# Half 1's memory attention behind half 0's router scores, later decoding of the second eight indices, and eight value slots inside the last query tile

**Profiler page.** One profiled execution on the slowest core, in us unless ns is written; L12 is line 12 of the kernel. 1 busy time (PEld: TensorE's weight loads), 2 busy tenths in 40 slices (PEclk: granted clock), 3 DMA queues, 4 the chain that ended last, 5 costly groups with the idle time before them and its releaser, 6 DMA issues.

```text
span 2240.4 us, 22280 instructions
## 1 busy us (share of the span) xinstructions
PE 1902.8 (85%) x6587; PEld 1124.7 (50%) x6587; DVE 1294.2 (58%) x2172; ACT 590.0 (26%) x1059; POOL 714.2 (32%) x621
## 2 busy tenths in 40 slices
PE   7999999999999999979997777777777777777777
PEld 6888787777778777644332222222222222222222
DVE  5545556777756553777345664665565466556444
ACT  4544435555544343111111111111111111111101
POOL 1000000101000000536455554554454555455542
PEclk9999999999989999999999999999999999999999
DMA  7566743444435655899999999999999999999998
GB/s 270 169 194 191 221 135 102 122 114 120 121 123 181 227 181 200 332 411 354 408 413 422 422 421 422 422 422 422 422 421 422 422 422 422 422 422 421 421 422 332
DMA packets 160383, 700.83 MB, mean 313 GB/s; under 512 B 15520, under 2 KB 19648, under 8 KB 94032
## 3 DMA queue, kind: packets, MB, share of 16 engines
q0 software_dynamic: 74144, 537.32, 58.0%
q1 hardware_dynamic: 85616, 161.89, 23.3%
q10 hardware_dynamic: 576, 1.05, 0.1%
HBM read 698.11 MB, written 2.10 MB: 313 GB/s over the span
## 4 chain that ended last, share of the span: by engine, by line
PE 44%; DMA 40%; DVE 5%; issue 5%; POOL 2%; ACT 2%; SPq 1%; POOLq 0%; DVEq 0%; ACTq 0%
DMA v_ring<-in_peer_v_dram,idx_v 30%; PE banks L1179 10%; PE banks L730 9%; PE banks L732 8%; PE banks L731 8%; DMA big<-in_peer_u_dram,idx_u 8%; PE banks L848 2%; DVE product L2190 2%; PE banks L710 1%; PE banks L1148 1%; POOL big L593 1%; DMA wraw<-in_w_xkv_dram 1%; POOL v_ring L602 1%; PE banks L832 1%; PE banks L1073 1%
## 5 line engine op out<-in xcount | busy, mean ns | idle before, releaser
L1179 PE MATMUL banks<-v_ring,kxT 128*128 128x512 f32 x1920 | 887.5, 606 | 274.7 <-DMA v_ring<-in_peer_v_dram,idx_v 271.4
L2190 DVE SCALAR_TENSOR_TENSOR product<-big,xn 128x2048 f32<-128x2048 f32 x256 | 586.7, 2292 | 416.4 <-DMA big<-in_peer_u_dram,idx_u 409.8
L1179 PEld LDWEIGHTS banks<-v_ring,kxT 128*128 128x128 f32 x1920 | 348.3, 190 | 812.0 <-ACT kxT L1623 393.5
L593 POOL DMA_INDIRECT big<-in_peer_u_dram,idx_u x256 | 358.3, 1400 | 204.2 <-DVE product L2190 106.0
L1717 DVE TENSOR_TENSOR ws<-wraw,ws 128x1024 fp32r<-128x1024 f32 (+1 forms) x248 | 295.0, 1194 | 219.0 <-ACT ws L1297 216.7
L602 POOL DMA_INDIRECT v_ring<-in_peer_v_dram,idx_v x240 | 285.6, 1190 | 418.7 <-PE banks L1179 377.7
L1623 ACT ACTIVATE kxT<-ident,ga 128x128 f32<-128x128 f32 x240 | 95.7, 401 | 962.2 <-PE banks L1179 962.2
L1297 ACT ACTIVATE ws<-wraw 128x1024 fp32r<-128x1024 f32 (+1 forms) x248 | 254.9, 1032 | 260.5 <-PE banks L732 209.2
L730 PE MATMUL banks<-ws,xr 128*128 128x512 f32 x736 | 295.6, 402 | 6.4 <-DVE ws L1717 2.4
L732 PE MATMUL banks<-ws,xr 128*128 128x512 f32 x736 | 287.9, 391 | 0.0
L731 PE MATMUL banks<-ws,xr 128*128 128x512 f32 x736 | 287.4, 390 | 0.0
(11 more groups left out here) (280 smaller groups left out, 1518.1 us busy)
## 6 DMA issues: line engine op xcount, KB each, us to landing
wraw<-in_w_in_dram SPq DMA_DIRECT2D x152, 512.0 KB, 3.6
wraw<-in_w_out_dram SPq DMA_DIRECT2D x32, 512.0 KB, 4.1
wq<-in_peer_wq_dram SPq DMA_DIRECT2D x21, 512.0 KB, 13.9
wraw<-in_w_xkv_dram SPq DMA_DIRECT2D x16, 512.0 KB, 7.9
wraw<-in_w_branch_da_dram SPq DMA_DIRECT2D x16, 512.0 KB, 3.6
wraw<-in_w_branch_nsa_dram SPq DMA_DIRECT2D x16, 512.0 KB, 3.7
wraw<-in_w_xq_dram SPq DMA_DIRECT2D x8, 512.0 KB, 3.7
wb<-in_peer_wq_dram SPq DMA_DIRECT2D x8, 512.0 KB, 7.0
```

What stands on the lines that cost most here:

```text
L593: nc.gpsimd.indirect_dma_start(u_ring[:, r, :], None, peer_u[0], bass.IndirectOffsetOnAxis(ap=idx_u[par][:, j:j + 1], axis=0)).then_inc(u_ ...
L1179: last = nc.tensor.matmul(V_BANKS[c][n], diag[:, r, :], v_ring[:, r, n * NW:(n + 1) * NW], start=(first and j == 0), stop=(final and j == ...
L2190: V.scalar_tensor_tensor(out=product, in0=u_ring[:, r, :], scalar=1.0, in1=xn3[:, par, :], op0=ALU.mult, op1=ALU.mult, accum_out=dots[:, p ...
```

**Timings so far.**

| | before |
|---|---|
| time, median of three | 2242.55 us (2241.31 to 2243.84) |
| the profiled execution's own time | 2242.45 us |
| its span in the trace | 2240.4 us |
| busy share of TensorE / VectorE / ScalarE / GpSimd | 85% / 58% / 26% / 32% |
| moved by DMA | 700.83 MB, of which the gathers (queue 0) 537.32 MB |
| rate in the slices from 1120 us on | 422 GB/s nearly throughout, DMA busy 0.9 or more |
| one piece of the router's weights (peer_wq) | 512 KB |

**Computes.**

```python
def memory_cross_attention(hn, memn, wq, wkv, wo):        # 4 heads of 128, memory of 256 rows
    q = (hn @ wq).reshape(B, S, X_HEADS, X_DH)
    kv = (memn @ wkv).reshape(B, M, 2, X_HEADS, X_DH)
    p = softmax(einsum('bshd,bmhd->bhsm', q, kv[:, :, 0]) * X_DH ** -0.5)
    o = einsum('bhsm,bmhd->bshd', p, kv[:, :, 1])
    return o.reshape(B, S, X_HEADS * X_DH) @ wo

def peer_ffn(xn, wq, keys1, keys2, U, V):                  # for each half of 128 tokens
    q = (xc @ wq).reshape(B, C, PEER_HEADS, PEER_DQ)       # 8 heads of 256 columns
    s1, s2 = q[..., :half] @ keys1.T, q[..., half:] @ keys2.T
    v1, i1 = top_k(s1, 16); v2, i2 = top_k(s2, 16)
    cand = v1[..., :, None] + v2[..., None, :]             # 16 x 16 pairs
    sc, ci = top_k(cand, 16)
    e = i1[ci // 16] * 128 + i2[ci % 16]                   # 16 of 16,384 experts
    g = softmax(sc)
    a = gelu(einsum('bchkd,bcd->bchk', U[e], xc))          # rows of 2048
    return einsum('bchk,bchkd->bcd', g * a, V[e])

h = h + mixed_attention_branches(rms_norm(h, norm_mix_g))
h = h + memory_cross_attention(rms_norm(h, norm_x_g), rms_norm(mem, norm_mem_g), w_xq, w_xkv, w_xo)
h = h + peer_ffn(rms_norm(h, norm_ffn_g), peer_wq, peer_keys1, peer_keys2, peer_u, peer_v)
return rms_norm(h, norm_final_g)
```

**Modification.**

- On TensorE, half 1's XT, XV, the transposes of its attention output and its four w_xo passes (4 to 7) move from between half 0's passes to behind half 0's h0 scores. Head 1's query pieces are done for each half by itself, three of them for half 0 between these steps. Half 1's attention output is scaled on ScalarE (x_out) and no longer on VectorE, and banks and buffers change to suit.
- SyncE's loads of weight pieces 8 to 10 wait as before for the last attention output and for both groups of its transposes.
- On VectorE the decoding of the first eight indices stays ahead; half 1's mean comes behind dot 0 and the second eight indices behind dot 1. The first route has scratch space of its own. GpSimd issues eight gathers of peer_u with the first eight indices, where it were four.
- ScalarE does query tile 2 ahead of the softmax of unit 2.
- In the last query tile a value slot of unit 0 follows every one of the eight pieces, where three followed the last three pieces and one the transposes. The gathers of peer_v for slots 4 to 7 stand between those of peer_u for unit 2.

The diff, cut to its core:

```diff
@@ -88,9 +88,9 @@
...
 G_OT = G_ATT
-G_MIX, G_X2, G_QX, G_OX, G_X3 = (G_OT + n for n in (8, 16, 24, 26, 28))
-G_H0T, G_H0S = (G_X3 + 4, G_X3 + 10), (G_X3 + 5, G_X3 + 11)
-G_H1T, G_H1S = G_X3 + 12, G_X3 + 13
+G_MIX, G_X2, G_QX = (G_OT + n for n in (8, 16, 24))
+G_OX, G_X3, G_H0T, G_H0S = ((G_QX + n, G_QX + m) for n, m in ((2, 9), (3, 10), (7, 14), (8, 15)))
+G_H1T, G_H1S = G_QX + 16, G_QX + 17
 GQ = G_H1S + 1 - 4
...
...
...
@@ -489,8 +491,8 @@
...
                 raw_piece(g)
-            for b in range(2):
-                sp.wait_ge(tp_ready[b], (G_OX + b) // 2 + 1)
+            for n in G_OX:
+                sp.wait_ge(tp_ready[n % 2], n // 2 + 1)
             raw_piece(2 * HP + 2)
@@ -649,26 +651,31 @@
...
             rsqrt(3, 1)
+            for j in range(RING, 8):
+                fetch_u(0, j, 0)
             pool.wait_ge(idx_ready, 1)
             keep_indices(0, 0)
-            for j in range(RING, 10):
+            for j in range(8, 12):
                 fetch_u(0, j, 0)
...
                 fetch_v(0, j, 0)
-            for j in range(10, PK):
+            for j in range(12, PK):
                 fetch_u(0, j, 0)
...
             pool.wait_ge(idx_ready, 3)
-            for j in range(U_LEAD):
+            for j in range(RING):
                 fetch_u(2, j, 0)
-            ahead = U_LEAD
-            for j in range(RING, PK):
+                fetch_v(0, RING + j, 0)
+            for j in range(RING, 2 * RING):
+                fetch_u(2, j, 0)
+            ahead = 2 * RING
+            for j in range(2 * RING, PK):
                 fetch_v(0, j, 0)
-                if (j - RING) % 3 != 2:
+                if j % 2 == 0:
                     fetch_u(2, ahead, 0)
@@ -1041,7 +1048,7 @@
...
             def XV(v):
-                hp, a, bank = v % 2, at[1][:, v % 2, :], B[5 if v == 1 else 7]
+                hp, a, bank = v % 2, x_at[v % 2], B[5 if v == 1 else 7]
                 values(48 + v, [(bank[:, m * P:(m + 1) * P],
@@ -1049,25 +1056,29 @@
...
                 pe.wait_ge(ev_done, 48 + 2 * c + 2 + 1)
-                transposes(G_OX + c, [(ox[:, c, t * P:(t + 1) * P], t * P) for t in range(X_H)])
+                transposes(G_OX[c], [(ox[:, c, t * P:(t + 1) * P], t * P) for t in range(X_H)])
 
...
                 c, n = p // X_H, p % X_H
-                dst = B[4 + p % 2 if c == 0 else p]
+                dst = B[XO_BANK[p]]
                 for k in ks:
...
                         if n == 0:
-                            evacuated(G_OX + c)
+                            evacuated(G_OX[c])
                         if p == 1:
                             pe.wait_ge(ev_done, 48 + 2 + 1)
-                        elif 2 <= p < 6:
+                        elif p in (2, 3):
                             pe.wait_ge(xo_free, p - 1)
+                        elif p == 4:
+                            pe.wait_ge(at_ready, 48 + X_H + 1)
+                        elif p == 5:
+                            pe.wait_ge(ev_done, 48 + X_H + 1)
                         elif p == 6:
-                            pe.wait_ge(at_ready, 48 + X_H + 1)
+                            pe.wait_ge(exp_done, 48 + X_H + LAG)
                         elif p == 7:
-                            pe.wait_ge(ev_done, 48 + X_H + 1)
+                            pe.wait_ge(act_steps, 8)
                     if c == 0 and k % KS == 0:
@@ -1078,13 +1089,13 @@
...
                 pe.wait_ge(xn_done, N_X3 + 4 * c + q + 1)
-                transposes(G_X3 + 6 * c + q, [(xn3[:, c, (4 * q + t) * P:(4 * q + t + 1) * P], t * P) for t in range(4)])
+                transposes(G_X3[c] + q, [(xn3[:, c, (4 * q + t) * P:(4 * q + t + 1) * P], t * P) for t in range(4)])
 
...
                     pe.wait_ge(wq_landed[raw_slot(n)], 16)
-                evacuated(G_X3 + 6 * c + n)
+                evacuated(G_X3[c] + n)
                 if n == 0:
@@ -1106,20 +1117,21 @@
...
                                             start=True, stop=True)
-                last.then_inc(tp_ready[1], 1)
-
-            def h1_piece(n):
+                last.then_inc(tp_ready[G_H0S[c] % 2], 1)
+
+            def h1_piece(n, c):
 
                 g = HP + n
-                pe.wait_ge(wq_landed[raw_slot(g)], 16)
+                if c == 0:
+                    pe.wait_ge(wq_landed[raw_slot(g)], 16)
                 if n == 0:
-                    pe.wait_ge(xo_free, 6)
-                for c in range(C):
-                    for k in range(HK):
-                        kk = n * HK + k
-                        last = nc.tensor.matmul(B[4 + c][:, 0:HW], xf[:, kk, c * P:(c + 1) * P], head_wide(raw_pieces[raw_slot(g)])[:, k, :],
-                                                start=(kk == 0), stop=(kk == KT - 1))
-                last.then_inc(wq_used, 1)
+                    pe.wait_ge(xo_free, 3 + c)
+                for k in range(HK):
+                    kk = n * HK + k
+                    last = nc.tensor.matmul(B[4 + c][:, 0:HW], xf[:, kk, c * P:(c + 1) * P], head_wide(raw_pieces[raw_slot(g)])[:, k, :],
+                                            start=(kk == 0), stop=(kk == KT - 1))
+                if c == 1:
+                    last.then_inc(wq_used, 1)
 
@@ -1190,57 +1202,55 @@
...
             xq_piece(WR + 3, 1)
-            XT(0)
+            XT(0), XT(1), XV(0)
             qx_transposes(1)
-            XT(1), XV(0), XV(1)
+            XV(1)
             evacuated(G_QX + 1)
...
                 pe.wait_ge(acc_free[c], T_XQ + 2)
-            XS(2), XS(3)
+            XS(2)
             ox_transposes(0)
-            xo_pass(0)
-            XT(2)
-            xo_pass(1, range(0, 2))
-            XT(3), XV(2)
-            xo_pass(1, range(2, 4))
-            XV(3)
+            XS(3)
+            xo_pass(0), xo_pass(1)
             x3_transposes(0, 0)
             xo_pass(2)
-            ox_transposes(1)
             x3_transposes(1, 0)
...
             h0_piece(2, 0), h0_piece(3, 0)
-            xo_pass(4, range(0, 1))
+            XT(2)
             h0_transposes(0)
-            xo_pass(4, range(1, 2))
+            XT(3)
             h0_scores(0)
-            xo_pass(4, range(2, 4)), xo_pass(5), xo_pass(6)
-            x3_transposes(0, 1)
-            xo_pass(7)
-            x3_transposes(1, 1)
-            x3_transposes(2, 1)
+            XV(2)
+            h1_piece(0, 0)
+            XV(3)
+            h1_piece(1, 0)
+            ox_transposes(1)
+            h1_piece(2, 0)
+            xo_pass(4), xo_pass(5), xo_pass(6), xo_pass(7)
+            for q in range(3):
+                x3_transposes(q, 1)
+            h1_piece(3, 0)
             h0_piece(0, 1), h0_piece(1, 1)
             x3_transposes(3, 1)
-            h0_piece(2, 1), h0_piece(3, 1), h1_piece(0)
+            h0_piece(2, 1), h0_piece(3, 1), h1_piece(0, 1), h1_piece(1, 1)
             h0_transposes(1)
-            h1_piece(1)
+            h1_piece(2, 1)
             h0_scores(1)
-            h1_piece(2), h1_piece(3), raw_tile_piece(1, 0)
+            h1_piece(3, 1), raw_tile_piece(1, 0)
             h1_transposes()
...
                     raw_tile_piece(i, n)
-                    if i == N_PQ - 1 and n >= PIECES - 3:
-                        v_slot(0, 0, n - PIECES + 3, first=True)
+                    if i == N_PQ - 1:
+                        v_slot(0, 0, n, first=True)
                 for c in range(C):
                     tile_transposes(i, c)
-                if i == N_PQ - 1:
-                    v_slot(0, 0, 3)
                 tile_scores(i)
@@ -1249,7 +1259,7 @@
...
 
-            v_step(0, 0, skip=RING)
+            v_step(0, 0, skip=PIECES)
 
@@ -1526,10 +1536,10 @@
...
             def ox_T(c):
-                evac(G_OX + c, oxT[:, :, c * P:(c + 1) * P], four(G_OX + c))
+                evac(G_OX[c], oxT[:, :, c * P:(c + 1) * P], four(G_OX[c]))
 
             def x3_T(q, c):
-                n = G_X3 + 6 * c + q
+                n = G_X3[c] + q
                 evac(n, xf[:, 4 * q:4 * q + 4, c * P:(c + 1) * P], four(n))
@@ -1544,17 +1554,14 @@
...
             x_exps(2), x_exps(3)
-            copy_pt(50, 2, 4, 1)
-            copy_pt(51, 3, 4, 1)
             x3_T(0, 0)
             h_square(0, 0)
-            ox_T(1)
             x3_T(1, 0)
...
             h_square(2, 0)
+            h_square(3, 0)
             x3_T(3, 0)
-            h_square(3, 0)
 
@@ -1588,19 +1595,31 @@
...
             def h0_T(c):
-                evac(G_H0T[c], qpT[:, 0:2, c * P:(c + 1) * P], B[2][:, 0:2 * P].rearrange("p (t s) -> p t s", t=2))
+                evac(G_H0T[c], qpT[:, 0:2, c * P:(c + 1) * P], B[2 + G_H0T[c] % 2][:, 0:2 * P].rearrange("p (t s) -> p t s", t=2))
+
+            def x_out(v):
+
+                act.wait_ge(pv_ready, 48 + v + 1 + LAG)
+                act.wait_ge(rec_ready, v - 1)
+                for m in range(2):
+                    last = A(ox[:, 1, (2 * (v % 2) + m) * P:(2 * (v % 2) + m + 1) * P], B[7][:, m * P:(m + 1) * P], ACT.Copy,
```

(76 more changed lines are left out.)

**Forecast.** The end moves by DMA idle time filled or opened before about 930 us, when gathers fill the engines, not by TensorE. Three holes sum to 0 - 2 - 4 = -6 us: 2236.5 us, range 2229 to 2243.

**Effect.** About level: a run takes 0.25% less time than it did.

The changed kernel takes 2235.57 us (median of 12 runs, 2234.85 to 2239.62) against 2241.99 us (12 runs of the kernel before beside it). The ratio is 0.9975, with a 95% interval of 0.9967 to 0.9983: faster by 5.6 us, between 3.8 and 7.4. (The two medians alone lie 6.4 us apart; the ratio and its interval are estimated over all runs.) The forecast was 2236.5 us.

The account below looks back on a forecast made before the run.

Parts of the forecast that it names:

- The first hole: DMA idle between 870 and 904 us; first gather 3.5 us earlier, later weight pieces give back 3.7 us; net about 0.
- the second hole: DMA idle at 920 to 930 us, 4 us; later decoding and four more early gathers were to take 2.
- The third hole: DMA idle at 1060 to 1070 us, 5 us; eight value slots and no TensorE wait near 1000 take 4.
- The strongest way to the other side: Value gathers 4 to 7 land late, TensorE stalls in last tile, third hole stays, first grows: 2245 us; slower 0.08.

**Why the prediction was nearly right in sum, and which terms were not.**

**What bounds the kernel: right, and the cause of the gain.** The forecast was that the end moves by the DMA engines' idle time before they are full for good, and not by TensorE. Before and after, 700.8 MB are moved, at 422 GB/s from 1160 to 2180 us. DMA idle time between 870 and 1160 us fell from 34.8 to 27.8 us, 2.63 MB more were moved by 1160 us (6.2 us at 422 GB/s), and the span fell from 2240.4 to 2234.0 us. In the traces of eight kernels (before, after, and six in which parts of the change were taken out or moved) the bytes moved by 1160 us give the span within 0.7 us, and the idle time within 2.3. The change gains 5.6 us (ratio 0.9975, 0.9967 to 0.9983) because it closes two holes in the DMA's work, one at 920 to 930 us (4.0 us to 0) and one at 1060 to 1070 us (5.0 to 0.2 us over the 20 us from 1060), and opens the first by 2.3 us: 2.3 - 4.0 - 4.8 = -6.5 us. The forecast had 0 - 2 - 4 = -6.

**The first hole, 870 to 910 us: mis-sized.** The forecast was 0, from a first gather 3.5 us earlier and three weight pieces that load later and cost 3.7. The first gather came 4.9 us earlier (899.63 against 904.55). Still the hole grew from 24.5 to 26.8 us, since the pieces leave 880 to 890 empty (a share of 0.01 where it was 0.40). Putting off those loads alone in the kernel before opened this hole by 4.7 us.

**Moved transfers are not lost: this was missed.** The forecast booked the 3.7 us of the pieces as a loss of their own, and the second hole as a matter of decoding and early gathers alone. But with only the loads put off the time stayed (ratio 0.9998, 0.9989 to 1.0007): the second hole shrank from 4.0 to 1.7 us, with 1.27 MB of weights moved in it where it had been 0.49, and the idle time between 1050 and 1070 went from 5.4 to 2.7. Weight pieces from SyncE and gathers from GpSimd fill each other's gaps. The Trainium skill states in "DMA: Bandwidth & Descriptors", section "Issuing engines are not separate DMA queues", that DMAs of all issuing engines end on the same 16 DMA engines and interleave. The trace agrees: 0.78 MB more of weights, 1.8 us at 422 GB/s, ran in a hole that the gathers had left.

**The second hole, 920 to 930 us: direction right, size and reason off.** The forecast took 2 of 4 us and credited the later decoding and the four extra early gathers. All 4.0 us went. With the decoding put back ahead of the dots, 1.6 us returned and the kernel was not measurably slower (0.9978 against 0.9975). The late weight pieces fill the larger share (2.3 us when they were put off alone), the decoding the smaller. The first and second hole together gave 28.5 - 26.8 = 1.7 us, where 2 had been forecast, because the two misses cancel, and that is luck. Measured without the last tile's part, the change gained 2.0 us, in an interval that just reaches nothing (ratio 0.9991, 0.9982 to 1.0).

**The third hole, 1060 to 1070 us: right in size, one of its two reasons wrong.** The forecast was 4 of 5 us, from eight value slots inside the last tile and from TensorE no longer waiting 9 us near 1000. The hole closed by 4.8 us, and the last tile's part (eight slots, the new order of the gathers, query tile 2 ahead of a softmax) put alone into the kernel before gained 4.5 us (ratio 0.998, 0.9971 to 0.9989). But TensorE's wait did not go. Query tile 2's evacuation no longer stands behind a softmax, yet the first value slot now stands 9.30 us behind the weights of unit 0, which VectorE forms behind dot 7 of unit 1; the forecast followed ScalarE's order and not the operand that the moved slots need. With those weights formed six dots earlier the slot ran 9.1 us earlier, the last tile ended 3.3 us earlier, and the ratio was 0.9961 (0.9948 to 0.9975), some 3 us better, though the interval overlaps that of the changed kernel. In the traces of the five kernels with eight slots the end of the last tile (1058.29 to 1067.97) and the span (2231.0 to 2241.9) move nearly one to one. So this wait probably had a price, by way of the gathers that it holds back: 1.2 MB more were moved by 1160 us with the earlier weights, at a nearly unchanged idle time (27.1 us).

The forecast also left out two things that bear on this hole. One is the order of the gathers: with the eight slots kept and the old order put back, the ratio was 0.9994 (0.9984 to 1.0004), and 1.3 MB less were moved between 1060 and 1090 us. The other is a load of 1.05 MB that waits for the last weight piece. It went out at 1058.37 instead of 1043.42 and all of it moved between 1060 and 1070 us, where the gathers went from 1.76 to 3.14 MB; so of the 2.4 MB that filled the hole the load was 1.05, and before, it had run at 1040 to 1060 us, where the engines were busy anyway. GpSimd's own wait behind TensorE even grew, from 7.67 to 8.86 us; it stood less early. Between 1001 us and the start of that wait it had issued 17 gathers before (by 1053.6) and 24 after (by 1063.3): 7 more, 7.3 MB, in 9.7 us in which 422 GB/s move 4.1 MB. That this surplus, with the load, kept the DMA engines busy while it stood is worked out from these counts and was not tried by itself.

**The strongest way to the other side did not come.** It needed value gather 4 to land late. In the changed kernel it is issued at 1024.82 and its slot at 1037.58 has no wait; issued at 1032.65, in the old order, it cost TensorE 0.68 us.

**What stays open.** The times of the kernel with the tile's part alone spread from 2232.99 to 2243.89 us, more than a change of this size. Its profiled execution was the longest, with unit 0's weights formed 5.1 us later than in the changed kernel (1012.79 against 1007.73) and its last tile 6.4 us later; whether this is what parts its long executions from its short ones stays open, as only this one was traced. The gain of 3 us from the earlier weights rests on five runs and on a comparison across intervals that overlap. No run delays the last tile and leaves all else as it was.

**What to carry to other kernels.**

Where a long last part runs the DMA engines full, price a change by the bytes that are moved ahead of it; the DMA's idle time, hole by hole, shows where they are lost, but is the rougher sum (2.3 us against 0.7 here). A transfer that is put off costs nothing if a later hole takes it in. Ask for each hole what is in flight when the issuing engine begins to wait, and not only how long it waits. When work is moved earlier, follow every operand it reads: it may only swap one wait for another, as the value slots did.

**What the runs showed of the hardware.**

After each of the longer waits here TensorE's granted clock was lower for a while, and the next step paid for it. The windows of the changed kernel and of the one with the weights formed earlier, in that order, for the same stretch:

```profile
1000.00:1010.00 10.00, 1.52 (x2) 0.84 (x3) 9.67 (x17) 1.68 (x6) 4.02 (x2) 0.57 1.01 382
```

```profile
1000.00:1010.00 10.00, 10.00 (x25) 4.45 (x24) 9.62 (x11) 0.56 (x3) 5.50 (x3) 1.00 1.00 391
```

A mean of 0.57 lies close to the lower of the two levels (1.2 of 2.4 GHz): the first window is mostly the 9.30 us of idle time, and in the second TensorE worked throughout, after an idle time of 1.54 us. A value slot takes 3.60 us at the full clock. It took 5.22 us behind 9.30 us of idle time, 6.53 behind 11.07, and 6.51 behind only 4.25, but 3.67 behind 1.54. So a wait of 4.25 us cost TensorE 2.9 us more, and the length of the wait does not order the cost: the mean granted clock over the step was 0.70 for the 5.22 us, 0.56 for the 6.53 and 0.57 for the 6.51. The Trainium skill, "TensorE: Matmul & The Clock Gate", Part 1, has these two levels, the lower for an idle array; the 0.57 of the idle stretch agrees.
